# One modulation unit moves from TensorE's attention stage to VectorE's feed-forward stage

## The diff under test

Unit 7 (the eighth) leaves the attention: four chunks and one turning fewer on TensorE. It is summed on VectorE with both lanes at `down` steps 1 to 4, one chunk (four instructions) a step. Unit 8 follows at steps 5 and 6, two chunks (of two instructions) each; unit 9 (the tenth) moves from `down` to `in1`, where three units are summed now. A second conditioning row is loaded by GpSimd beside the first, and ScalarE takes the SiLU of both before it splits the next weight. The folding of the norm's rows into unit 7's columns moves from the attention's end to `down` step 9.

```diff
-MOD_PRE, MOD_ATT0, MOD_ATT = 2, 4, 4
-SUMMED = (2, 3, 8, 9, 10, 11)
+MOD_PRE, MOD_ATT0, MOD_ATT = 2, 4, 3
+SUMMED = (2, 3, 7, 8, 9, 10, 11)
...
-            return range(2 if u < MOD_ATT0 else 1)
+            return range(2 if u < 8 else 1)
...
-                     "down": {1: [32], 2: [33], 3: [34, 35], 4: [36, 37], 5: [38, 39]},
-                     "in1": {3: [40], 4: [41], 5: [42], 6: [43], 7: [44], 8: [45], 9: [46, 47]}}
+                     "down": {1: [28], 2: [29], 3: [30], 4: [31], 5: [32, 33], 6: [34, 35]},
+                     "in1": {3: [36], 4: [37, 38], 5: [39], 6: [40, 41], 7: [42, 43], 8: [44, 45], 9: [46, 47]}}
...
-                    gp.dma_start(CROW1[:, 0, :], vecs[96:104].rearrange("r q -> (r q)").partition_broadcast(P))\
-                        .then_inc(s_crow, 16)
+                    for s in range(2):
+                        gp.dma_start(CROWL[s][:, :], vecs[96 + 8 * s:104 + 8 * s].rearrange("r q -> (r q)")
+                                     .partition_broadcast(P)).then_inc(s_crow, 16)
...
-                    act.wait_ge(s_crow, 32)
-                    fn(CROW1[:, :, :], CROW1[:, :, :], ACT.Silu).then_inc(s_csilu, 1)
+                    act.wait_ge(s_crow, 48)
+                    for s in range(2):
+                        fn(CROWL[s][:, :], CROWL[s][:, :], ACT.Silu).then_inc(s_csilu, 1)
...
-                fold(0, 3, 0)
-                fold(1, 0, 1).then_inc(s_fold, 1)
+                fold(0, 3, 0).then_inc(s_fold, 1)
...
                 mod_products("down", i)
+                if i == 9:
+                    dve.wait_ge(s_modc, 8)
+                    fold(1, 0, 1).then_inc(s_fold, 1)
                 if i == DU:
                     dve.wait_ge(s_ln, 4)
                     residual(1, 0)
```

More of the change, by code:

```diff
@@ L188, in trunk @@
         CROWS = sb("CROWS", [P, 2, D], F32, R0 + 66 * K)
-        CROW1 = sb("CROW1", [P, 1, D], F32, R0 + 60 * K)
+        CROWL = [sb(f"CROWL{s}", [P, D], F32, at) for s, at in enumerate((R0 + 60 * K, 32 * K))]
+        WASTEL = [sb(f"WASTEL{t}", [P, D], F32, at * K) for t, at in enumerate((36, 40))]
         WASTE = [sb(f"WASTE{t}", [P, D], F32, R0 + at * K) for t, at in enumerate((74, 58))]
@@ L1183, in turn_latents @@
                     pe.wait_ge(s_yread, y_read[1] + 4)
-                    pe.wait_ge(s_modc, 10)
+                    pe.wait_ge(s_fold, 2)
                 pe.wait_ge(s_xh, ln_before[1] + n + 1)
@@ L2020, in h_phase @@
                 l, seg = h // 2, 3 * (h % 2)
-                act.wait_ge(s_modc, 10)
+                act.wait_ge(s_modc, 6)
                 for dt in range(KT):
@@ L2608, in mod_products @@
                     lanes = len(mod_lanes(u))
-                    rows = CROWS if lanes == 2 else CROW1
+                    rows = [CROWS[:, 0, :], CROWS[:, 1, :]] if u < MOD_ATT0 else [r[:, :] for r in CROWL]
+                    waste = WASTE if u < MOD_ATT0 else WASTEL
                     if q == 0:
-                        dve.wait_ge(s_csilu, 1 if lanes == 2 else 2)
+                        dve.wait_ge(s_csilu, 1 if u < MOD_ATT0 else 3)
                     if m == MQ * (MOD_ATT0 + MOD_ATT):
@@ L2617, in mod_products @@
                         for lane in range(lanes):
-                            last = v.tensor_tensor_reduce(out=w[:, t, :] if lane == lanes - 1 else WASTE[t][:, :], in0=w[:, t, :],
-                                                          in1=rows[:, lane, :], scale=1.0, scalar=0.0, op0=ALU.mult,
+                            last = v.tensor_tensor_reduce(out=w[:, t, :] if lane == lanes - 1 else waste[t][:, :], in0=w[:, t, :],
+                                                          in1=rows[lane], scale=1.0, scalar=0.0, op0=ALU.mult,
                                                           op1=ALU.add,
```

## What the kernel has to compute

```python
sc = jax.nn.silu(c)
scc = jax.nn.silu(c_ctx)
for l in range(DEPTH):
    mod_x = (sc @ w_mod[l] + b_mod[l])[:, None, :]
    mod_c = (scc @ w_mod[l] + b_mod[l])[None, None, :]
    shx1, scx1, gx1, shx2, scx2, gx2 = jnp.split(mod_x, 6, axis=-1)
    shc1, scc1, gc1, shc2, scc2, gc2 = jnp.split(mod_c, 6, axis=-1)
    hx = x * (1.0 + scx1) + shx1
    hc = ctx * (1.0 + scc1) + shc1
    ...
    x = _layernorm(DN_ALPHA * x + gx1 * yx, ln_g[l, 0], ln_b[l, 0])
    ...
```

## Baseline

| | before |
|---|---|
| time, median of three | 1701.33 us |
| profiled execution: its time, its span | 1701.01 us, 1699.0 us |
| TensorE busy, whole span | 1596.0 us (94%) |
| VectorE busy, whole span | 951.4 us (56%) |
| layer 0's attention and its output projection, 185 to 300 us: TensorE, VectorE, ScalarE busy | 111.92, 79.01, 67.00 us of 115 |
| feed-forward's second part, 595 to 610 us: TensorE, VectorE busy | 15.00, 14.62 us of 15 |
| layer 1's first projection, 700 to 770 us: TensorE, VectorE busy | 70.00, 46.73 us of 70 |

### Its profile

The page is one execution under the profiler, slowest core; times in us unless marked ns, Lnnn a source line. Parts: engine busy times, 40 slices in busy tenths (PEclk is TensorE's granted clock), DMA queues, the critical chain, the costliest instruction groups (busy, mean ns, idle before and its releaser), DMA issues.

```text
span 1699.0 us, 27547 instructions
## 1 busy us (share of the span) xinstructions
PE 1596.0 (94%) x11088; PEld 1195.8 (70%) x11088; DVE 951.4 (56%) x1424; ACT 653.8 (38%) x954; POOL 29.8 (2%) x51
## 2 busy tenths in 40 slices
PE   5999999999999999999999999999989989988896
PEld 3786578999998788786756667765556666665563
DVE  2677866999997677956643333334443322223365
ACT  2324772544445336226542333333332322223241
POOL 1300000000000000000000000000000000000000
PEclk8999999999999999999999999999999999999999
DMA  9867532233334642562599999999999999999997
GB/s 365 230 226 255 179 111 87 72 103 100 100 112 158 225 162 92 185 219 75 205 389 415 421 411 409 406 397 417 413 420 420 421 420 420 420 419 412 420 390 278
DMA packets 110687, 483.44 MB, mean 285 GB/s; under 512 B 8251, under 2 KB 45289, under 8 KB 60897
## 3 DMA queue, kind: packets, MB, share of 16 engines
q1 hardware_dynamic: 107680, 472.60, 71.1%
q0 software_dynamic: 2880, 9.08, 2.2%
HBM read 478.78 MB, written 2.87 MB: 283 GB/s over the span
## 4 chain that ended last, share of the span: by engine, by line
PE 62%; DMA 16%; DVE 10%; ACT 6%; issue 5%; SPq 0%; DVEq 0%; ACTq 0%
PE PS L1055 16%; PE PS L1057 15%; PE PS L1056 15%; DMA RAWB<-in_w_exp_up 9%; PE PS L1694 4%; DMA RAWB<-in_w_exp_down 3%; ACT BH L2383 3%; DMA RAWA<-in_w_exp_down 2%; PE PS L1332 2%; PE PS L1766 2%; DVE RAWBL L3368 1%; PE PS L1342 1%; PE PS L1089 1%; PE PS L1354 1%; DVE WL L2575 1%
## 5 line engine op out<-in xcount | busy, mean ns | idle before, releaser
L3368 DVE TENSOR_TENSOR RAWBL<-RAWB,BH 128x2048 fp32r<-128x2048 f32 x44 | 100.9, 2292 | 268.1 <-ACT BH L2383 268.1
L1055 PE MATMUL PS<-HH,WH 128*128 128x256 f32 (+1 forms) x600 | 192.8, 321 | 10.9 <-DVE WL L2575 3.6
L3368 DVE TENSOR_TENSOR RAWAL<-RAWA,BH 128x2048 fp32r<-128x2048 f32 x40 | 91.7, 2292 | 193.0 <-ACT BH L2383 192.3
L1055 PE MATMUL PS<-BH,HE 128*128 128x512 f32 x448 | 181.3, 405 | 10.5 <-DVE RAWBL L3368 9.8
L1057 PE MATMUL PS<-HH,WL 128*128 128x256 f32 (+1 forms) x600 | 191.1, 318 | 0.0
L1056 PE MATMUL PS<-HL,WH 128*128 128x256 f32 (+1 forms) x600 | 191.1, 318 | 0.0
L1057 PE MATMUL PS<-BH,LE 128*128 128x512 f32 x448 | 175.3, 391 | 0.0
L2383 ACT ACTIVATE BH<-RAWB 128x2048 fp32r<-128x2048 f32 x44 | 84.2, 1914 | 231.4 <-DMA RAWB<-in_w_exp_up 137.6
L2383 ACT ACTIVATE BH<-RAWA 128x2048 fp32r<-128x2048 f32 x40 | 76.5, 1913 | 205.8 <-DMA RAWA<-in_w_exp_up 122.3
L2575 DVE TENSOR_TENSOR WL<-RAW,WH 128x2048 fp32r<-128x2048 f32 (+1 forms) x41 | 91.8, 2239 | 101.9 <-ACT WH L1963 101.7
L1055 PEld LDWEIGHTS PS<-HH,WH 128*128 128x128 f32 x600 | 115.6, 193 | 23.0 <-DVE WL L2575 5.1
(11 more groups left out here) (420 smaller groups left out, 3171.0 us busy)
## 6 DMA issues: line engine op xcount, KB each, us to landing
RAWB<-in_w_exp_up SPq DMA_DIRECT2D x106, 1024.0 KB, 10.4
RAWA<-in_w_exp_up SPq DMA_DIRECT2D x106, 1024.0 KB, 10.6
RAWA<-in_w_exp_down SPq DMA_DIRECT2D x56, 1024.0 KB, 9.8
RAWB<-in_w_exp_down SPq DMA_DIRECT2D x56, 1024.0 KB, 9.8
RAW<-in_w_mod SPq DMA_DIRECT2D x48, 1024.0 KB, 5.1
RAW<-in_w_ffn_up SPq DMA_DIRECT2D x22, 1024.0 KB, 5.3
RAW<-in_w_in_c SPq DMA_DIRECT2D x12, 1024.0 KB, 5.2
RAW<-in_w_ffn_down SPq DMA_DIRECT2D x10, 1024.0 KB, 5.2
```

Of the source, the lines that this page charges most:

```text
L1055: mm(ps, ah, bh, start=start, stop=False)
L3368: v.tensor_tensor(expert_low(big_place(a, i, end), i), expert_raw(big_place(a, i, end), i), BH[:, a % 2, :].bitcast(F32), ALU.subtract).th ...
```

## Expected

TensorE was taken to bound all three stages touched; -3 us (attention) + 4.6 (step 6) + 1 (second conditioning row) was told as about +3 us, giving 1704 us, 0.15% slower, range 1698 to 1710 us.

## On the chip

The edit hardly moved the run time (+0.34%).

The changed kernel takes 1705.56 us (median of 11 runs) against 1700.02 us for the kernel before, timed beside it (11 runs): a ratio of 1.0034, 95% interval 1.0024 to 1.0044, so 4 to 7.5 us slower. The forecast was 1704 us. The profiled execution took 1703.11 us, its span 1701.0 us.

The account below looks back on a forecast made before the run.

Parts of the forecast that it names:

- The step on which the forecast rested: Feed-forward's second part, step 6: four VectorE products of 1.22 us ahead of the residual put about 4.6 us on the path.
- The attention's gain: Attention: four chunks and one turning fewer on TensorE gain 2 to 4 us, likeliest 3.
- The second conditioning row: Start of the feed-forward's second part: second row and SiLU delay the next weight's split by perhaps 3 us, about 1 lost.
- The second projection: Second projection: four more chunks of about 2.3 us each fall in VectorE's gaps or lead over TensorE; no wait expected.
- the way to a much slower kernel: Second row and second projection's weights late, 3 us each, only 2 us gained in the attention: about 1710 us.

## Afterwards

### Why the prediction was right, and which terms were off

**The main cause.** The changed kernel is 5.5 us slower (1705.56 against 1700.02 us) because two modulation chunks, four VectorE products of 1.22 us, were put at a step of the feed-forward's second part where VectorE has no time to spare: step 6, ahead of the residual (the update of the first output half) and of the low parts that TensorE needs next. TensorE waited 5.14 us for them where it had waited 0.39. With these two chunks moved to steps 8 and 9, and nothing else changed, the wait was 0.19 us and the kernel took 1697.51 us, with the kernel before at 1700.92 us beside it; with one of the two left in place the wait was 2.51 us and the time 1700.34 us.

**The step on which the forecast rested held.** It said that the four products at step 6 stand in front of a wait that already existed, so that about 4.6 us are lost and nothing gives them back. Measured from the eighth weight unit to the tenth: 27.17 us against 22.43, so 4.74 us. On VectorE the four products and their unit's closing addition took 4.93 us, from 599.48 to 604.41 us; 0.2 us of that, the closing addition, step 5 had before and no longer has. The Trainium skill, VectorE: DVE Perf Modes, The TRN2 errata, gives (N+151)/0.96 ns for an fp32 addition of two tensors; worked out from it for 1024 elements, an estimate of 1224 ns. The multiply-and-sum instructions of this trace agree with it, 1.22 us each.

**What the forecast left out: the clock behind the wait.** The forecast counted the wait alone. After 5.14 us without work TensorE ran at a granted clock of 0.50, its 1.2 GHz level, from 617.77 to about 620.9 us, and its matmuls took 0.63 us and not 0.39. The stretch from this unit to the fourth unit of the second projection took 1.55 us longer than before. Filled with five multiplications that nothing reads, the same wait ended at the same time (27.18 us behind the eighth unit) and the clock behind it was 1.00, with the matmuls at 0.39 us; that kernel took 1704.17 us. So here the wait cost 4.74 us, in both traces alike, and the clock 1.55 us more, read from one. The Trainium skill, TensorE: Matmul & The Clock Gate, What's actually happening, tells of this gate with the same two levels: an engine found idle falls to 1.2 GHz and returns to 2.4 GHz once it is busy. The trace agrees, 0.50 and then 1.00.

**The attention's gain was sized too high.** The forecast put 3 us on it (2 to 4) and it was 1.84 us; all five kernels with the change have 93.38 or 93.39 us there, against 95.23. Four chunks of 1.07 us and a turning left TensorE, but a round fell only from 7.07 to 6.66 us: the forecast saw in the profile before that a round without a chunk did not shrink by a whole chunk, and then counted up to 1 us for it all the same. That profile gave less: the round without a chunk took 6.87 us with a turning of 0.28 us in it, so without the turning some 0.5 us less than a round with a chunk. Measured was 0.41 us less for a round; four of them leave some 0.2 us of the 1.84 us for the turning. What holds a round at 6.66 us was not tried.

**The second conditioning row cost what was said.** About 1 us was forecast, 0.94 us measured up to the eighth weight unit: ScalarE waits 2.49 us for two rows where it waited 0.87 us for one, takes 2.01 us for two SiLUs where it took 1.06, and TensorE waits 0.86 us for low parts that VectorE makes only behind what ScalarE splits next. With the SiLUs behind that split this wait was gone and 0.79 us came back.

**The second projection cost next to nothing**, as forecast: TensorE was busy 70.00 of 70 us between 700 and 770 us, and the stretch from its fourth unit up to the experts grew by 0.13 us, with VectorE's busy time in those 70 us at 58.95 and not 46.73. So the way to a much slower kernel that the forecast named, the second row and the second projection's weights late by 3 us each, did not come about.

The sum was forecast as -3 + 4.6 + 1, which is +2.6 and was told as about +3 us; it is -1.84 + 0.94 + 4.74 + 1.55 + 0.13 = +5.5 us, twice as much. The two terms that were off lean the same way, by 1.2 us for the gain and 1.55 us for the clock. The direction and the largest cost came from the right mechanism; that the time still lies in the range of 1698 to 1710 us is owed to its width and not to the sum.

**What stays open.** With the two chunks at steps 8 and 9 the kernel was 2.2 to 5.8 us faster than the one before, while the marks of its one trace explain 1.3 us of it. The start, ahead of everything that was changed, takes 145.14 to 147.65 us in the six traces, and the experts 806.4 to 808.1 us; whether the rest is such scatter was not tried. Part of it may be clock: the mean granted clock averages 0.9918 over that kernel's 11 executions and 0.9898 over the 33 of the kernel before, among which 0.001 less went with some 0.9 us more. By that, an estimate, 1.8 us go with the clock; why it is lower in the kernel before is not shown.

### What to carry to other kernels

Work moved to an engine with spare time on the whole can cost nothing at one place and its full length at another: find, in the timeline of the engine that receives it, the steps whose result the limiting engine already waits for, however shortly, and keep them free. The gain of work taken from a busy engine is read from a round that lacks it (here 0.4 us for an operation of 1.07 us), not from the operation's length. Add to a long wait on TensorE what its slower clock may take behind it: 1.55 us here behind 5.14 us, and nothing behind 2.51 us, each in one trace.

### What the runs showed of the hardware

The clock can fall behind short waits too, but not in every execution. Ahead of the second projection TensorE waits about 1.08 us and then about 1.80 us for ScalarE in all six traces. The table of busy time behind these waits, of the kernel before and then of the one with one chunk at step 6, shows the granted clock at 0.67 in one and at 1.00 in the other:

```profile
656.00:660.00 4.00, 4.00 (x26) 4.00 (x26) 3.85 (x5) 1.43 (x2) 0.00 (x0) 0.67 0.00 0
```
```profile
656.00:660.00 4.00, 4.00 (x35) 4.00 (x35) 3.80 (x5) 1.04 (x2) 0.00 (x0) 1.00 0.00 0
```

The clock fell there in the traces of the kernels before and after (0.58 in the latter from 658 to 662 us), and not in the four experiments; in those it fell once between 862 and 876 us, where the first two stay at full. Among the experts too its falls differ: one near 1270 us in the traces before and after, one near 1380 us with the chunks at steps 8 and 9, none with the wait filled, up to the last 20 us. From the tenth weight unit of the feed-forward's second part to the fourth of the second projection 58.37 to 58.40 us pass in the four traces without a slow stretch, 59.86 with one and 61.41 with two: about 1.5 us for each. The four experiments lose 1.6 to 1.8 us behind that, where theirs falls. So about 1.5 us can stand at one or the other place of a trace though the code at both is the same, and two single traces must be compared over both places before a small difference is explained. What decides between the places is not shown.
